# Another placing of the second stream's steps within the expert passes of a fused transformer kernel

### What does this kernel compute?

```python
def hierarchical_moe(h, w_group, b_group, w_router, b_router, w1, w3, w2):
    ...
    def expert_block(args):
        xb, e = args
        return (jax.nn.silu(xb @ w1[e]) * (xb @ w3[e])) @ w2[e]
    y_slots = lax.map(expert_block, (x_slots, blk_expert)).reshape(P, D)
    ...
# the context half of the first layer of the second block (swa_mixer, then swiglu)
    h, hc = x, ctx
    ...
        a = modulate(h, g_mix[i], sh1, sc1)
        ac = modulate(hc, g_mix[i], sh1c, sc1c)
        ...
        if need_ctx:
            hc = hc + gt1c * yc
            hc = hc + gt2c * swiglu(modulate(hc, g_ffn[i], sh2c, sc2c), w_gate_up[i], w_down[i])
```

### Which lines change?

Only the table of the plan for the expert passes changes; the work, the list of steps and their order stay. Each string is a pass, each digit the number of context steps at g, 0, 1, 2, 3, t, 4, 5, s in turn. Both tables hold 69 steps in layer 0 and 44 in layer 1.

```diff
-MOE_PLAN = (("111121112", "111111111", "112111111", "111112111", "121112112", "211221111", "211100000"),
-            ("211211200", "000000011", "001112111", "000000011", "020021101", "000001011", "011111011", "211100000"))
+MOE_PLAN = (("111212111",) * 6 + ("111000000",),
+            ("111111111", "000100000", "111111111", "000100000", "111111111", "000100000", "111111111", "221000000"))
```

### Where does the old version spend its time?

How to read it: one execution, slowest core, us unless ns; L and a number is a source line. 1 busy time by engine, 2 the same in 40 slices (tenths; PEclk the granted TensorE clock), 3 DMA queues, 4 the chain that set the end, 5 groups by cost and what they waited for, 6 DMA issues and landing times.

```text
span 2491.9 us, 28470 instructions
## 1 busy us (share of the span) xinstructions
PE 2165.5 (87%) x11292; PEld 1532.7 (62%) x11292; DVE 870.7 (35%) x2049; ACT 461.3 (19%) x1149; POOL 26.8 (1%) x43
## 2 busy tenths in 40 slices
PE   5997977889995798898998986797899999789999
PEld 4755734455662484675564542384688887468888
DVE  4755543311111356451121231258333014751000
ACT  1211223201000113120001211136310011441000
POOL 0000000000000000000000000000000000100000
PEclk8998988999998899899999998898999999899999
DMA  9995599899999876059898999930258433213330
GB/s 397 400 374 235 210 416 404 372 421 410 390 384 421 354 297 273 1 238 421 331 376 361 391 418 399 398 117 34 81 218 322 169 118 135 93 47 131 139 118 17
DMA packets 94194, 675.02 MB, mean 271 GB/s; under 512 B 10849, under 2 KB 11137, under 8 KB 12529
## 3 DMA queue, kind: packets, MB, share of 16 engines
q1 hardware_dynamic: 91296, 664.84, 65.8%
q0 software_dynamic: 2048, 5.21, 0.8%
q10 hardware_dynamic: 720, 3.17, 0.3%
HBM read 672.13 MB, written 1.05 MB: 270 GB/s over the span
## 4 chain that ended last, share of the span: by engine, by line
PE 67%; DMA 18%; DVE 11%; issue 2%; ACT 1%; SPq 1%; DVEq 0%; ACTq 0%
PE bank L802 66%; DMA ring<-in_moe_w 15%; DMA ring<-in_even_w_in 1%; DVE scratch L1976 1%; DVE work L2481 1%; DMA ring<-in_even_w_out 1%; DVE tiny L2469 1%; DVE work L1976 1%; SPq L732 1%; DVE work L2492 1%; ACT scratch L1449 0%; DVE work L2384 0%; DVE ring L1862 0%; DVE tiny L2491 0%; PE bank L1331 0%
## 5 line engine op out<-in xcount | busy, mean ns | idle before, releaser
L802 PE MATMUL bank<-u,ring 128*128 128x256 f32 x2912 | 651.0, 386 | 40.3 <-ACT u L1449 11.0
L802 PEld LDWEIGHTS bank<-u,ring 128*128 128x128 f32 x2912 | 562.7, 194 | 125.6 <-issue 30.5
L802 PE MATMUL bank<-ring,work 128*32 128x512 f32 (+2 forms) x2880 | 415.6, 666 | 128.5 <-DMA ring<-in_moe_w 111.6
L802 PEld LDWEIGHTS bank<-ring,work 128*32 128x32 f32 (+2 forms) x2880 | 122.3, 124 | 378.6 <-issue 376.0
L802 PE MATMUL bank<-scratch,ring 128*128 128x256 f32 x1120 | 255.3, 384 | 3.0 <-ACT scratch L1449 3.0
L1449 ACT ACTIVATE work<-bank 128x256 f32<-128x256 f32 (+2 forms) x144 | 69.9, 486 | 962.4 <-PE bank L802 753.9
L802 PEld LDWEIGHTS bank<-scratch,ring 128*128 128x128 f32 x1120 | 211.0, 191 | 56.4 <-issue 23.6
L802 PE MATMUL bank<-work 128*128 128x128 f32 (+4 forms) x1120 | 188.7, 342 | 21.5 <-ACT work L1449 5.4
L802 PEld LDWEIGHTS bank<-work 128*128 128x128 f32 (+2 forms) x1120 | 155.6, 200 | 56.2 <-issue 26.2
L802 PE MATMUL bank<-work,ring 128*128 128x256 f32 x704 | 152.4, 379 | 2.6 <-DVE work L2517 2.6
L802 PEld LDWEIGHTS bank<-work,ring 128*128 128x128 f32 x704 | 133.6, 190 | 21.4 <-issue 3.3
(11 more groups left out here) (248 smaller groups left out, 1704.6 us busy)
## 6 DMA issues: line engine op xcount, KB each, us to landing
ring<-in_moe_w SPq DMA_DIRECT2D x360, 1024.0 KB, 16.3
ring<-in_w_ada_t SPq DMA_DIRECT2D x60, 1024.0 KB, 11.9
ring<-in_w_gate_up SPq DMA_DIRECT2D x44, 1024.0 KB, 6.8
ring<-in_w_ada SPq DMA_DIRECT2D x36, 1024.0 KB, 12.1
ring<-in_w_down SPq DMA_DIRECT2D x23, 1024.0 KB, 6.9
ring<-in_ctx_gate_up SPq DMA_DIRECT2D x22, 1024.0 KB, 16.7
ring<-in_even_w_in SPq DMA_DIRECT2D x14, 1024.0 KB, 13.6
ring<-in_odd_w_in SPq DMA_DIRECT2D x12, 1024.0 KB, 9.8
```

Of the source, the lines that this page charges most:

```text
L802: return pe.matmul(o, l, r, start=start, stop=stop, skip_group_check=True)
```

### How long did it take before?

| | before |
|---|---|
| median of 3 runs | 2487.71 us (2484.38 to 2494.10) |
| the profiled execution | 2494.1 us, span 2491.9 us |
| PE busy | 2165.5 us, 87% of the span |
| DVE, ACT busy | 870.7 us, 461.3 us |
| chain that ended last | PE 67%, DMA 18%, DVE 11% |
| of it, waits for expert weights | 15% |
| bytes read from HBM | 672.13 MB, 270 GB/s over the span |
| mean granted TensorE clock | 0.948 of full |

### What did the forecast say?

The prediction took weight transfers at 421 GB/s as the bound, movable only where the full ring waits for PE. Layer 0's -7 us and layer 1's +6 us gave -1 us, to about 2487 us, range 2473 to 2504 us.

### What happened to the run time?

The edit cost 0.72% of the run time.

The changed kernel took 2509.66 us (median of 6 runs, 2501.75 to 2513.55) against 2490.62 us for the kernel before on the same chip: a ratio of 1.0072, 95% interval 1.0051 to 1.0092, or 13 to 23 us slower. The profiled execution took 2509.73 us, with a span of 2507.9 us.

What follows compares the result with a forecast made beforehand.

Steps and rivals of the forecast that it cites:

- the transfers bound the expert stages at 421 GB/s: Expert stages: weight transfers are the bound, 421 GB/s when nothing holds them; time moves only where the full ring waits for PE.
- layer 0 would give 7 us: Layer 0's pass boundaries: up to two tiles go at one and one tile at the next, 7 us saved.
- that among the context's attention heads: Layer 0's heads, where 7 us were lost: they stay as dense as before, so nothing was counted.
- The price of a tile: One context tile on PE: taken to cost 8 x 384 ns = 3.1 us.
- layer 1 would lose 6 us: Layer 1, around the first small pass: steps go from two to four, two more tiles, 6 us added.
- nothing would change at the other two small passes: Layer 1, around the other two small passes: step counts stay at four and at three, nothing added.
- steps moved within big passes are free: Layer 1's big passes: steps moved within them fall into waits for weights and cost nothing.
- The predicted term itself: Layer 1, first small pass: two more tiles before the next big pass's phase 0 add 6 us.
- The way to a slower kernel that was named: Layer 1's three small-pass places: full-ring stretches two tiles longer, 19 us, layer 0 giving nothing; 2507 us; slower had chance 0.20.

### Why was the prediction wrong?

The kernel was predicted to stay where it was (2487 us, 2504 at most) and took 2509.66 us. The main cause: the new table of layer 1 parts pairs of context tiles (projection steps of the second stream) that share one 1 MB load, and puts phases of the expert passes between the two. The ring of 12 slots is refilled strictly in order, so the slot of the shared load, held until its second tile, keeps back every load behind it, though their slots are free. The two kernels that take this out got back 12 and 13 of the 21 us that layer 1 lost in the timed runs; the rest is open. Three facts show the cause. With the same order of work on PE, a load of its own for each of the five second tiles took the kernel from a ratio of 1.0072 to 1.0022, 12 us, despite 5 MB more to move; with the two tiles of each of these five pairs put next to each other, and no byte added, the ratio was 1.0019, 13 us less. In the kernel before, two such loads issued ahead of the loads of a small pass (one of a single expert), with nothing else changed, cost 18 us (ratio 1.0071, interval 1.0049 to 1.0092). And the full stops of the transfers in layer 1's experts grew from 23.7 to 48.8 us with the change, by 25.1 us, while the time from layer 0's last hidden product (DVE's product of a pass's hidden rows) to layer 1's last grew by 23.4 us. With layer 1's table alone put back the loss was gone (ratio 0.9988).

Step by step:

- That the transfers bound the expert stages at 421 GB/s, and that only their stops can move the time, was right to within a few us. In the profiled executions 25.1 us of extra stops stand beside 23.4 us of extra time (25.2 us if it is counted from layer 1's own first hidden product; that this agrees to 0.1 us is luck). With two loads issued early it was 20.4 us of stops and 17.5 us of time, and with the five pairs put together 4.6 and 6.2 us.
- That layer 0 would give 7 us, at the boundaries between passes where two tiles became one, fits the traces: from its first to its last hidden product 485.1 us became 477.4 us, and the rates of 410, 390 and 384 GB/s became 421, 420 and 421. The stops of 2.5 and 2.8 us at 651 and 731 us, the two boundaries named, are gone; that among the context's attention heads stays (5.3 us before, 5.9 us after), as said. With layer 0's new table alone the timed runs gained 3 us, with an interval that reaches zero, so the size of the gain is not settled. The price of a tile was set too low: it was taken as 8 matmuls of 384 ns, 3.1 us, but the timelines show 16 matmul records and 3.6 us for one.
- That layer 1 would lose 6 us, for two more tiles between the first big pass and the next, was the step that failed. It counted the steps from a big pass's phase 5 to the next big pass's phase 0 and held that nothing would change at the other two small passes and that steps moved within big passes are free. (At the third small pass the count is four before and after, not three; that changes nothing in the sum.) It looked at how much work lies between two releases, and not at which slot a tile releases. A tile of 3.6 us just behind phase 0 of a big pass looked free; as the second user of a slot loaded before that phase it kept the phase's four free slots from being filled: five loads were issued within 2.46 us when it was done, and the stop there lasted 13.5 us, against 10 us in two pieces before. A single tile in the small pass, behind its phase 2, kept SyncE waiting for 21.1 us and cost a stop of 6.6 us where there had been none. Layer 1 lost 21 us (1.0072 against 0.9988) by the runs, 23 to 25 us in the trace.
- The predicted term itself, 6 us for two more tiles at the first small pass, seems to be there as well. With the pairs put together, and so no slot held over a phase at these places, the kernel still took 0.31% (8 us) more than with layer 1's old table. In the traces of these two the time from layer 0's last hidden product to that of the first small pass is 376.2 against 367.8 us, 8.4 us more. The same ten context steps lie in it, but two more of them behind the big pass's phase 3. No run isolated this, so the cause of these 8 us stays open.
- The way to a slower kernel that was named gave 2507 us, near the 2509.66 us measured, but by another mechanism: two tiles' time at each of three places. That the number comes near is luck. The kernel with two early loads lost 18 us with every tile in its place, which that way cannot explain.
- The clock is not the main cause. Between 1100 and 1612 us the mean granted TensorE clock was 0.94 of full in the kernel before, 0.92 in the changed one and again 0.94 in the kernel with two early loads, which was 18 us slower all the same. What the slightly lower clock of the changed kernel adds on top was not measured.

The Trainium skill, page "Perfetto Trace Analysis", section "DMA Instruction — HWDGE (DVE, Sync)", says that the sequencer waits for the semaphores of a DMA first, and is free for its next instruction only after it has issued this one. By that rule one unfulfilled wait holds back all that SyncE is to issue later. The traces agree: nothing was issued between 1161.82 and 1183.42 us in the changed kernel, then four loads in 2.06 us, three of them into slots that were free already.

### What carries over to other kernels?

In a buffer ring that is refilled in order, the cost of moving a consumer is not only its own time but also how long it keeps the oldest slot: list, for each load, its last user, and see what lies between its first and last user. Keep users of one load next to each other, above all around stretches that use slots slowly; a second copy of a load can be cheaper than a held slot (5 MB more, 12 us less here). A plan with the same sums for each pass is not the same plan.

### What did the hardware show beyond that?

SyncE's silence and the stop of the transfers lie far apart. In the changed kernel the last issue before the first stop was at 1161.82 us, the queued loads went on (a mean of 367 GB/s from 1162.2 to 1177.4 us), and the transfers stopped at 1177.7 us, 15.9 us later, for 6.6 us only; at the second stop, with fewer loads queued, a silence of 19.9 us (1196.04 to 1215.92) cost 13.5 us. So a wait of SyncE is only worth what it exceeds the queued bytes by, and the stops are to be read in windows of the transfer rate. SyncE's waits are a poor measure of them. Between 1155 and 1222 us the line of the expert loads shows 50.1 us of waits in the changed kernel and 44.5 us before, which looks like almost nothing; over all its lines it is 67.8 against 56.5 us, 11.3 us more, beside 10 us more of stops. But over the whole of 1100 to 1612 us the kernel with the pairs put together waited 8 us less than the kernel before (386.0 against 394.0 us), and its transfers stopped for 4.6 us longer.
